# Fetching the first weight slabs of the output phase one phase earlier, and feeding its first step pass by pass

## The chip, the cores and the metric

The kernel runs on one core of a Trainium2 chip. The metric is the device time of one execution in microseconds (us), and the time of a kernel is the median of several executions. One execution is recorded by the hardware profiler; its rows are what is read here. The engines are TensorE (PE in the rows), VectorE (DVE), ScalarE (ACT), GpSimd (POOL) and SyncE (SP), which issues the transfers.

## What is computed

The reference is one inference step of a hybrid recurrent decoder of two layers, for a prompt group (512 tokens) and a sample group (8 sequences of 4 tokens) that share the weights; in the kernel they are 544 columns. Cut to what matters here:

```python
def _block(x, ..., w_out, norm2_w, w_gate_up, w_down):
    ...
    mix = jnp.concatenate([y_ml, y_gd, y_hg], axis=-1).astype(dt)      # 1024 features
    x = x + jnp.einsum('bte,ed->btd', mix, w_out)                      # 1024 x 1024
    h2 = _rmsnorm(x, norm2_w).astype(dt)
    gate, up = jnp.split(jnp.einsum('btd,df->btf', h2, w_gate_up), 2, axis=-1)
    x = x + jnp.einsum('btf,fd->btd', jax.nn.silu(gate) * up, w_down)
    return x, C, n, m, S_gd, new_buf, S_hg
```

## The kernel before

Each layer is a row of phases: input projection, preparation, the recurrence over the prompt's four chunks, the sample group's step (the sample phase, `chunk_phase` with `c` None), and the output phase (`output_phase`: `w_out`, gate and up, down). Each phase is a block in which every engine has its own straight program; engines meet only at counted semaphores, and at a barrier at the end of each phase. There is no scheduler: the order on each engine is the order in which the code is written.

**Products.** Features lie on the 128 partitions, tokens along the row. A weight slab is 128 x 512, and `h` has KT = 8 tiles of 128 x 544. A product in f32 is made of three passes: weights and activations are each split into a high part (a cast, done by ScalarE) and a low part (the difference, done by VectorE), and TensorE adds high x high, high x low and low x high into one bank:

```python
def three_passes(pe, out, wH, wL, hH, hL, first, last):
    pe.matmul(out, wH, hH, start=first, stop=False)
    pe.matmul(out, wH, hL, start=False, stop=False)
    return pe.matmul(out, wL, hH, start=False, stop=last)
```

They are lines 332, 333 and 334 in the rows. A group of 512 output features takes 8 steps (k = 0 to 7), one slab each; a step feeds 8 banks (4 feature tiles, 2 token halves of 272 columns), so it is 24 matmuls. `feature_group` writes a group.

**Slabs.** `Slabs` holds 8 slots. `load` (line 367) has SyncE wait until the slot's former slab was split, then fetch 256 KB; `high` (line 372) is ScalarE's cast, which waits for the load and until the slot's former high and low parts were used by TensorE; `low` (line 376) is VectorE's subtraction. The activation tiles are split the same way by `h.high` (line 434) and `h.low` (line 438).

**The start of the output phase.** `w_out` has OUT = 2 groups, so 16 slabs; SyncE issues the loads of both once the barrier has let it in. ScalarE casts three `h` tiles, then alternates slab and `h` tile; VectorE follows, after 11 semaphore additions that mark slots and banks as free (`all_split` is 8 of them). TensorE makes 8 additions of its own (`all_free`) and starts when slab 0 and tile 0 are both split. Then come 11 gate and up groups and two down groups of 22 steps. Among the gate loads SyncE issues the stores of the sample group's states.

In the sample phase SyncE loads the stored states and stores the prompt's; after its last issue (line 965) it waits for those stores and has nothing else to do. GpSimd has no part in the output phase.

Of the kernel before, what the change touches and what calls it, by code (L numbers as in the profile page):

```python
# [20 lines left out]
F32 = mybir.dt.float32  # L21
F32R = mybir.dt.float32r
U32 = mybir.dt.uint32
ALU = mybir.AluOpType
# [3 lines left out]
P = 128  # L28
# [3 lines left out]
HALF = TOK // 2  # L32
# [5 lines left out]
KT = D // P  # L38
# [291 lines left out]
# [7 lines that stand above are left out]
def rows_of(w, one, k, cols):  # L337

    return w[one, k * P:(k + 1) * P, cols].rearrange("o p n -> (o p) n")
# [47 lines left out]
HALF_OF = (slice(0, HALF), slice(HALF, TOK))  # L387
# [63 lines left out]
            behind(k - 1)  # L451


def feature_group(pe, m, sig, slabs, h, n, g, h_base=None):


    for k in range(KT):
        slabs.wait(pe, k, n)
        if h_base is not None:
            pe.wait_ge(sig["h_split"], h_base + k + 1)  # L460
        for b in range(8):
            t, half = b // 2, b % 2
            if k == 0:
                pe.wait_ge(sig["first_banks_read" if b < 4 else "last_banks_read"], 4 * g + b % 4 + 1)
            tile = slice(t * P, (t + 1) * P)
            mm = three_passes(pe, m.bank[b][:, 0:HALF], slabs.highs[:, k, tile], slabs.lows[:, k, tile],
                              h.highs[:, k, HALF_OF[half]], h.lows[:, k, HALF_OF[half]], k == 0, k == KT - 1)
            if k == KT - 1:
                mm.then_inc(sig["bank_done"], 1)
            elif b == 7:  # L470
                mm.then_inc(slabs.used(k), 1)
# [475 lines left out]
def store_head(sp, d, l, st, who, h, sig):  # L947

    one = bass.ds(l, 1)
    odd = h % 2  # L950
    half, pair = slice(64 * odd, 64 * odd + 64), h // 2
    seqs = slice(odd, odd + 1) if who == "p" else slice(0, NSEQ)
    sp.dma_start(d[who + "_S"][one, :, h].rearrange("o b k v -> k (o b) v"), st["S_gd"][:, h]
                 ).then_inc(sig["state_stored"], 16)
    sp.dma_start(d[who + "_C"][one, :, h].rearrange("o b k v -> k (o b) v"),
                 st["C_ml"][half, pair, seqs, 0:DKM]).then_inc(sig["state_stored"], 16)
    sp.dma_start(d[who + "_n"][one, :, h].rearrange("o b (k x) -> k (o b) x", x=1),
                 st["C_ml"][half, pair, seqs, DKM:]).then_inc(sig["state_stored"], 16)
    sp.dma_start(d[who + "_H"][one, :, h].rearrange("o b k v -> k (o b) v"), st["S_hg"][half, pair, seqs]
                 ).then_inc(sig["state_stored"], 16)  # L960


def store_maxima(sp, d, l, who, last_m, sig):

    sp.dma_start(d[who + "_m"][bass.ds(l, 1)].rearrange("o b h -> (o b) h"), last_m
                 ).then_inc(sig["state_stored"], 16)


def store_states(sp, m, d, l, st, who, last_m, sig):

    for h in range(H):
        store_head(sp, d, l, st, who, h, sig)
    store_maxima(sp, d, l, who, last_m, sig)
# [5 lines left out]
def chunk_phase(nc, m, st, nseq, c, d=None, l=None, prompt=None):  # L979
# [115 lines left out]
    with phase(nc) as (sig, block):  # L1095
        if sample:
            @block.sync
            def _(sp):

                load_states(sp, m, d, l, st, sig)  # L1100
                store_states(sp, m, d, l, prompt, "p", m.mcol[P - 1:P, :], sig)
                sp.wait_ge(sig["state_stored"], STORES)

        @block.scalar
        def _(act):
# [1708 lines left out]
            ml_state(CHUNKS - 1)  # L2814


def output_phase(nc, m, d, l, st):


    one = bass.ds(l, 1)  # L2820
    OUT, UP = D // 512, FF // 256
# [8 lines left out]
    def slot_fill(e):  # L2830

        return e % SLOTS, (DOWN0 if e % SLOTS < KT else 0) + e // SLOTS
# [17 lines left out]
    with parts, phase(nc) as (sig, block):  # L2850
        def tensor(shape, dtype):
            return parts.enter_context(m.tensor(shape, dtype))

        slabs = Slabs(sig, m.down_slab, tensor([SLOTS, 512], F32R), tensor([SLOTS, 512], F32R))
        h = Moving(sig, m.hT, tensor([KT, TOK], F32R), tensor([KT, TOK], F32R))
        first = (tensor([TOK], F32R), tensor([TOK], F32R))

        def act_parts(k):

            return (first[0][:, :], first[1][:, :]) if k == 0 else (h.highs[:, k % KT], h.lows[:, k % KT])  # L2860

        @block.sync
        def _(sp):
            with sp.Fori(0, OUT) as j:
                for k in range(KT):
                    slabs.load(sp, k, j, rows_of(d["w_out"], one, k, bass.ds(j * 512, 512)))
            w = d["w_gate_up"].rearrange("l p (g n) -> l p g n", g=2)

            def load_group(j, ks):
                for k in ks:  # L2870
                    slabs.load(sp, k, OUT + j, w[one, k * P:(k + 1) * P, :, bass.ds(j * 256, 256)]
                               .rearrange("o p g n -> (o p) g n"))

            load_group(0, range(KT))
            store_head(sp, d, l, st, "s", 0, sig)
            load_group(1, range(4))
            store_head(sp, d, l, st, "s", 1, sig)
            load_group(1, range(4, KT))
            store_head(sp, d, l, st, "s", 2, sig)
            load_group(2, range(4))  # L2880
            store_head(sp, d, l, st, "s", 3, sig)
            store_maxima(sp, d, l, "s", m.mcol_s[DSEQ - 1:SAMP:DSEQ, :], sig)
            load_group(2, range(4, KT))
            with sp.Fori(3, UP) as j:
                load_group(j, range(KT))
            with sp.Fori(0, 2) as j:
                for k in range(FT):
                    s, n = slot_fill(k)
                    slabs.load(sp, s, n + 2 * j, rows_of(d["w_down"], one, k, bass.ds(j * 512, 512)))
            sp.wait_ge(sig["state_stored"], STORES)  # L2890

        def first_gate_group(pe):

# [31 lines left out]

        @block.tensor
        def _(pe):
            slabs.all_free(pe)
            feature_group(pe, m, sig, slabs, h, 0, 0, h_base=0)
            feature_group(pe, m, sig, slabs, h, 1, 1)  # L2930
            first_gate_group(pe)
            with pe.Fori(OUT + 1, DOWN0) as g:
                feature_group(pe, m, sig, slabs, h, g, g)
            with pe.Fori(0, 2) as j:
                for k in range(FT):
                    s, n = slot_fill(k)
                    slabs.wait(pe, s, n + 2 * j)
                    pe.wait_ge(sig["act_split"], FT * j + k + 1)
                    for b in range(8):
                        t, half = b // 2, b % 2  # L2940
                        if k == 0:
                            pe.wait_ge(sig["first_banks_read" if b < 4 else "last_banks_read"],
                                       4 * j + 4 * DOWN0 + b % 4 + 1)
                        tile = slice(t * P, (t + 1) * P)
                        high, low = (x[:, HALF_OF[half]] for x in act_parts(k))
                        mm = three_passes(pe, m.bank[b][:, 0:HALF], slabs.highs[:, s, tile], slabs.lows[:, s, tile],
                                          high, low, k == 0, k == FT - 1)
                        if k == FT - 1:
                            mm.then_inc(sig["bank_done"], 1)
                        elif b == 7:  # L2950
                            mm.then_inc(slabs.used(s), 1)

        def down(split, tile, evac, more):

# [14 lines left out]
        def _(act):  # L2969
            def high(k, n):  # L2970
                first = isinstance(n, int) and n == 0
                slabs.high(act, k, n, freed=(sig["bank_done"], 8 * n) if k == KT - 1 and not first else None)
# [17 lines left out]
                    act.wait_ge(sig["first_banks_read"], 4 * g + b + 5)  # L2990
                    act.activation(silu[:, b, :], silu[:, b, :], ACT.Silu).then_inc(sig["gate_silu"], 1)  # L2991

            for k in range(3):
                h.high(act, k, wait=False)
            for k in range(KT):
                high(k, 0)
                if k + 3 < KT:
                    h.high(act, k + 3, wait=False)
            for k in range(KT):
                high(k, 1)  # L3000
            def moving(k):
# [50 lines left out]
        def _(dve):  # L3052
            def low(s, n):
                slabs.low(dve, s, n)
# [39 lines left out]
                    x = m.act[:, bass.ds(2 * (g - OUT) + b // 2, 1), HALF_OF[b % 2]].rearrange("p o n -> p (o n)")  # L3094
                    dve.tensor_tensor(x, silu[:, b, :], x, ALU.mult).then_inc(sig["products"], 1)

            slabs.all_split(dve)
            dve.sem_inc(sig["first_banks_read"], 4)
            dve.sem_inc(sig["last_banks_read"], 4)
            dve.sem_inc(sig["products"], 4)  # L3100
            for k in range(3):
                h.low(dve, k)
            for k in range(KT):
                low(k, 0)
                if k + 3 < KT:
                    h.low(dve, k + 3)
            for k in range(6):
                low(k, 1)
            add(0, 0)
# [189 lines left out]
```

## Time and profile before

| what | value |
|---|---|
| time, median of 3 runs | 1882.0 us (1879.62 to 1887.36) |
| profiled execution | 1880.19 us, of which the span of its instructions is 1878.4 us |
| TensorE busy | 1728.2 us, 92% of the span |
| TensorE's granted clock, mean | 0.966 of full |
| VectorE, ScalarE, GpSimd busy | 969.6, 834.8, 99.4 us |
| bytes read from memory | 121.5 MB, 70 GB/s together with those written |

Busy is the time in which an engine has an instruction under way; "idle before, releaser" names what an engine had waited for. The median stands 1.8 us above the profiled execution.

### The profile page before, as it was taken

How to read it: one execution, taken by the hardware profiler on the slowest of the kernel's cores; microseconds unless marked ns; L12 is line 12 of the kernel's file. 1: busy time of each engine (PE TensorE's matmuls, PEld its weight loads, DVE VectorE, ACT ScalarE, POOL GpSimd, SP SyncE). 2: the span in 40 equal slices, each digit the busy share in tenths (PEclk: the TensorE clock that was granted, in tenths of full speed). 3: DMA queues.
4: the chain of work that ended last, by engine and by line, in shares of the span. 5: the costliest groups of instructions: out<-in, count | busy, mean ns of one | idle time of the engine just before them, and what ended most of it. 6: DMA issues, size and time to landing. Idle time of an engine off the chain costs nothing. (4 is left out here: it accounts for less than half of the span.)

```text
span 1878.4 us, 35801 instructions
## 1 busy us (share of the span) xinstructions
PE 1728.2 (92%) x13452; PEld 1658.4 (88%) x13452; DVE 969.6 (52%) x2140; ACT 834.8 (44%) x1861; POOL 99.4 (5%) x171
## 2 busy tenths in 40 slices
PE   5999978887899999999979999789779999999998
PEld 4999968776799999999979998688659999999997
DVE  5365356766653334454453932676665544445353
ACT  5234644666343333334342455466553433333343
POOL 0020110003000000000000110100120000000000
PEclk8999999997899999999989999999889999999998
DMA  4321100004475332322043210000136733233211
GB/s 158 110 85 41 46 4 1 1 1 77 140 100 132 89 86 87 106 79 79 0 142 92 81 57 1 5 1 1 48 70 151 116 98 89 84 89 110 74 46 48
DMA packets 128709, 132.83 MB, mean 71 GB/s; under 512 B 32630, under 2 KB 95522, under 8 KB 128584
## 3 DMA queue, kind: packets, MB, share of 16 engines
q1 hardware_dynamic: 128584, 131.22, 26.4%
q8 instruction: 71, 1.16, 0.3%
q14 instruction: 54, 0.44, 0.1%
HBM read 121.53 MB, written 9.66 MB: 70 GB/s over the span
## 5 line engine op out<-in xcount | busy, mean ns | idle before, releaser
L332 PE MATMUL bank<-arena 128*128 128x272 f32 (+4 forms) x3488 | 1011.3, 290 | 20.9 <-DVE arena L376 14.9
L334 PE MATMUL bank<-arena 128*128 128x272 f32 (+4 forms) x3488 | 1008.5, 289 | 0.0
L333 PE MATMUL bank<-arena 128*128 128x272 f32 (+4 forms) x3488 | 1004.0, 288 | 0.0
L332 PEld LDWEIGHTS bank<-arena 128*128 128x128 f32 (+1 forms) x3488 | 652.4, 187 | 26.3 <-DVE arena L376 14.6
L333 PEld LDWEIGHTS bank<-arena 128*128 128x128 f32 (+1 forms) x3488 | 653.6, 187 | 3.0 <-issue 2.1
L334 PEld LDWEIGHTS bank<-arena 128*128 128x128 f32 (+1 forms) x3488 | 653.3, 187 | 0.9
L376 DVE TENSOR_TENSOR arena<-sbuf,arena 128x512 fp32r<-128x512 f32 x296 | 201.1, 689 | 303.3 <-ACT arena L372 303.3
L372 ACT CAST arena<-sbuf 128x512 fp32r<-128x512 f32 x296 | 180.3, 618 | 328.9 <-PE bank L334 318.5
L3062 DVE TENSOR_TENSOR arena<-sbuf,arena 128x544 fp32r<-128x544 f32 x88 | 63.8, 725 | 132.7 <-ACT arena L2986 132.7
L2986 ACT CAST arena<-sbuf 128x544 fp32r<-128x544 f32 x88 | 56.9, 647 | 156.1 <-PE bank L334 151.1
L372 ACT CAST arena<-arena 128x512 fp32r<-128x512 f32 (+1 forms) x128 | 77.7, 622 | 108.5 <-PE bank L334 100.0
L376 DVE TENSOR_TENSOR arena<-arena 128x512 fp32r<-128x512 f32 (+1 forms) x128 | 87.3, 702 | 74.6 <-ACT arena L372 74.1
L741 DVE COPY sbuf<-bank 128x260 f32<-128x260 f32 (+9 forms) x96 | 30.3, 371 | 118.4 <-PE bank L334 118.4
L2577 DVE COPY_PREDICATED arena<-sbuf,bank 128x256 f32<-128x256 uint32 x48 | 23.3, 486 | 74.1 <-PE bank L2053 74.1
L753 DVE SCALAR_TENSOR_TENSOR sbuf<-sbuf 128x512 f32<-128x512 f32 x72 | 57.7, 802 | 2.6
L2053 PE MATMUL bank<-arena 128*128 128x128 f32 x384 | 54.4, 285 | 4.8 <-ACT arena L2286 4.4
L3082 DVE TENSOR_TENSOR sbuf<-bank,sbuf 128x272 f32<-128x272 f32 x88 | 33.7, 439 | 47.6 <-PE bank L334 47.6
L2053 PEld LDWEIGHTS bank<-arena 128*128 128x128 f32 x384 | 46.5, 191 | 11.3 <-ACT arena L2286 11.2
L2991 ACT ACTIVATE sbuf<-sbuf 128x272 f32<-128x272 f32 x88 | 33.5, 432 | 48.2 <-DVE sbuf L3082 48.2
L1984 PE MATMUL bank<-sbuf,arena 128*128 128x128 f32 x272 | 42.6, 281 | 12.8 <-DVE arena L2577 4.8
L2045 PE MATMUL bank<-arena 128*128 128x128 f32 x384 | 51.5, 277 | 2.8 <-ACT arena L2275 2.3
L2045 PEld LDWEIGHTS bank<-arena 128*128 128x128 f32 x384 | 46.6, 192 | 4.7 <-ACT arena L2275 4.7
(388 smaller groups left out, 1805.7 us busy)
## 6 DMA issues: line engine op xcount, KB each, us to landing
sbuf<-in_w_gate_up SPq DMA_DIRECT2D x176, 256.0 KB, 3.1
arena<-in_w_in SPq DMA_DIRECT2D x96, 256.0 KB, 2.9
sbuf<-in_w_down SPq DMA_DIRECT2D x88, 256.0 KB, 2.7
arena<-in_w_in SPq DMA_DIRECT2D x32, 260.0 KB, 2.6
sbuf<-in_w_out SPq DMA_DIRECT2D x32, 256.0 KB, 4.1
sbuf<-in_state_gdn_S SPq DMA_DIRECT2D x8, 512.0 KB, 6.4
out_s_S<-sbuf SPq DMA_DIRECT2D x8, 512.0 KB
arena<-in_x_prompt SPq DMA_DIRECT2D x4, 512.0 KB, 7.3
```

The costliest lines, as they stand in the source:

```text
L332: pe.matmul(out, wH, hH, start=first, stop=False)
L333: pe.matmul(out, wH, hL, start=False, stop=False)
L334: return pe.matmul(out, wL, hH, start=False, stop=last)
L372: act.copy(self.highs[:, s, 0:width], self.raw[:, s, 0:width]).then_inc(self.sig[f"slot{s}_high"], 1)
L376: dve.tensor_tensor(self.lows[:, s, 0:width], self.raw[:, s, 0:width], self.highs[:, s, 0:width].bitcast(F32), ALU.subtract).then_inc(self ...
L753: dve.scalar_tensor_tensor(out=acc[b], in0=src, scalar=w, in1=acc[b], op0=ALU.mult, op1=ALU.add).then_inc(sig[f"conv{b}"], 1)
L1984: mm = pe.transpose(bank[:, base + k * P:base + (k + 1) * P], src(k), ident)
L2045: mm = pe.matmul(B0[:, h * T:(h + 1) * T], A[c % 2][:, h], x[:, h], start=True, stop=True)
L2053: mm = pe.matmul(B0[:, h * T:(h + 1) * T], Y[:, h], twice(p1[:, h]), start=True, stop=True)
L2986: act.copy(act_parts(e % FT)[0], m.act[:, e % FT]).then_inc(sig["act_high"], 1)
L3062: dve.tensor_tensor(low, m.act[:, e % FT], high.bitcast(F32), ALU.subtract).then_inc(sig["act_split"], 1)
L3082: dve.tensor_tensor(silu[:, b, :], m.bank[b][:, 0:HALF], rstd[:, HALF_OF[b % 2]], ALU.mult).then_inc(sig["first_banks_read"], 1)
```

## The change

The eight slabs of the first `w_out` group are no longer fetched in the output phase but at the end of the sample phase's transfers, into memory that the sample phase does not use (the prompt's columns of `mlF` and `hgF`, `ahead`). The sample phase ends only when they have landed. In the output phase ScalarE and VectorE split them from there, alternating with the `h` tiles from the first on, and SyncE begins with the second group's eight slabs. The first step (k = 0) goes through all eight banks with high x high, then all with high x low, then all with low x high (`first_products`), each pass behind its own wait; TensorE's 8 additions stand behind it, and VectorE's 11 additions are made by GpSimd.

```diff
-def feature_group(pe, m, sig, slabs, h, n, g, h_base=None):
-    for k in range(KT):
+def feature_group(pe, m, sig, slabs, h, n, g, h_base=None, begin=0):
+    for k in range(begin, KT):
...
                 store_states(sp, m, d, l, prompt, "p", m.mcol[P - 1:P, :], sig)
+                for k in range(KT):
+                    sp.dma_start(ahead(m, k), rows_of(d["w_out"], bass.ds(l, 1), k, slice(0, 512))
+                                 ).then_inc(sig["ahead_loaded"], 16)
                 sp.wait_ge(sig["state_stored"], STORES)
+                sp.wait_ge(sig["ahead_loaded"], 16 * KT)
...
+def ahead(m, k):
+    return (m.mlF if k < 4 else m.hgF)[:, k % 4, 0:512]
...
-            with sp.Fori(0, OUT) as j:
-                for k in range(KT):
-                    slabs.load(sp, k, j, rows_of(d["w_out"], one, k, bass.ds(j * 512, 512)))
+            for k in range(KT):
+                sp.dma_start(slabs.raw[:, k, :], rows_of(d["w_out"], one, k, slice(512, 1024))
+                             ).then_inc(sig[f"slot{k}_loaded"], 16)
...
+            for k in range(KT):
+                sp.sem_inc(sig[f"slot{k}_loaded"], 16)
...
+        def first_products(pe):
+            def products(w, x):
+                for b in range(8):
+                    mm = pe.matmul(m.bank[b][:, 0:HALF], w[:, 0, b // 2 * P:(b // 2 + 1) * P], x[:, 0, HALF_OF[b % 2]],
+                                   start=w is slabs.highs and x is h.highs, stop=False)
+                return mm
+            pe.wait_ge(sig["h_high"], 1)
+            pe.wait_ge(sig["slot0_high"], 1)
+            products(slabs.highs, h.highs)
+            pe.wait_ge(sig["h_split"], 1)
+            products(slabs.highs, h.lows)
+            slabs.wait(pe, 0, 0)
+            products(slabs.lows, h.highs).then_inc(slabs.used(0), 1)
...
         @block.tensor
+            first_products(pe)
             slabs.all_free(pe)
-            feature_group(pe, m, sig, slabs, h, 0, 0, h_base=0)
+            feature_group(pe, m, sig, slabs, h, 0, 0, h_base=0, begin=1)
...
+        @block.gpsimd
+            slabs.all_split(pool)
+            pool.sem_inc(sig["first_banks_read"], 4)
+            pool.sem_inc(sig["last_banks_read"], 4)
+            pool.sem_inc(sig["products"], 4)
...
         @block.scalar
-            for k in range(3):
-                h.high(act, k, wait=False)
             for k in range(KT):
-                high(k, 0)
-                if k + 3 < KT:
-                    h.high(act, k + 3, wait=False)
+                h.high(act, k, wait=False)
+                act.copy(slabs.highs[:, k, :], ahead(m, k)).then_inc(sig[f"slot{k}_high"], 1)
...
         @block.vector
-            slabs.all_split(dve)
-            dve.sem_inc(sig["first_banks_read"], 4)
-            dve.sem_inc(sig["last_banks_read"], 4)
-            dve.sem_inc(sig["products"], 4)
-            for k in range(3):
+            for k in range(KT):
                 h.low(dve, k)
-            for k in range(KT):
-                low(k, 0)
-                if k + 3 < KT:
-                    h.low(dve, k + 3)
+                dve.wait_ge(sig[f"slot{k}_high"], 1)
+                dve.tensor_tensor(slabs.lows[:, k, :], ahead(m, k), slabs.highs[:, k, :].bitcast(F32), ALU.subtract
+                                  ).then_inc(sig[f"slot{k}_split"], 1)
```

Where the instructions stand now. ScalarE at the start of the output phase, before (L434 casts an `h` tile, L372 a slab, L1248 is the sample phase's last copy):

```order
L1248 COPY sbuf<-bank 128x4x32
L111 UNCONDITIONAL_BRANCH
L2968 UNCONDITIONAL_BRANCH
L434 CAST arena<-sbuf 128x544 x3
L372 CAST arena<-sbuf 128x512
L434 CAST arena<-sbuf 128x544
```

and now (L3030 casts a slab that was fetched ahead):

```order
L1252 COPY sbuf<-bank 128x4x32
L111 UNCONDITIONAL_BRANCH
L3003 UNCONDITIONAL_BRANCH
L434 CAST arena<-sbuf 128x544
L3030 CAST arena<-sbuf 128x512
L434 CAST arena<-sbuf 128x544
L3030 CAST arena<-sbuf 128x512
```

The cast of slab 0 moved from fourth to second place.

SyncE, the difference from the end of the sample phase on (L965 is the last store of the prompt's states, L367 a load into a slot; the waits are not shown):

```order
 L965 DMA out_p_m<-sbuf 1x4
-L111 UNCONDITIONAL_BRANCH
-L2862 UNCONDITIONAL_BRANCH
-L2864 UNCONDITIONAL_BRANCH
-L2864 ISA
-L367 ISA
-L367 DMA sbuf<-in_w_out 128x512
...
+L1103 ISA
+L1103 DMA sbuf<-in_w_out 128x512
...
+L111 UNCONDITIONAL_BRANCH
+L2871 UNCONDITIONAL_BRANCH
+L2874 ISA
+L2874 DMA sbuf<-in_w_out 128x512
```

Eight loads of `w_out` (L1103) now stand ahead of the phase's end (L111), and the eight behind it (L2874) are the second group's.

TensorE, the difference at the same place (L2907 is the matmul of `first_products`):

```order
-L2926 UNCONDITIONAL_BRANCH
...
+L2953 UNCONDITIONAL_BRANCH
+L2907 MATMUL bank<-arena 128x272 x24
+L332 MATMUL bank<-arena 128x272
+L333 MATMUL bank<-arena 128x272
+L334 MATMUL bank<-arena 128x272
```

The first step's 24 matmuls are one run of L2907; the triples of L332, L333 and L334 begin with k = 1.

## Rows read from the trace of the kernel before

**Rows 1.** The page: busy times (1), and loads of `w_out` with time to landing (6)
```profile
PE 1728.2 (92%) x13452; PEld 1658.4 (88%) x13452; DVE 969.6 (52%) x2140; ACT 834.8 (44%) x1861; POOL 99.4 (5%) x171
...
sbuf<-in_w_out SPq DMA_DIRECT2D x32, 256.0 KB, 4.1
```

**Rows 2.** TensorE's waits, 478 to 925 us: us in total, times, longest
```profile
PE bank L332 <- DVE arena L376: 6.7, 1, 6.7
PE bank L332 <- ACT sbuf L3022: 0.5, 1, 0.5
PE bank L332 <- DVE arena L3062: 0.4, 1, 0.4
```

**Rows 3.** Timeline, TensorE, layer 1: start us, us, instruction, [idle before <- releaser]
```profile
466.66 6.50 PE L1834 MATMUL bank<-arena 128*128 128x512 f32 x14
...
477.35 0.40 PE L1872 MATMUL bank<-sbuf,arena 32*128 32x32 f32 x4 [0.59 <-DVE sbuf L1328]
484.49 0.59 PE L332 MATMUL bank<-arena 128*128 128x272 f32 x1 [6.74 <-DVE arena L376]
484.88 0.43 PE L333 MATMUL bank<-arena 128*128 128x272 f32 x1
...
489.64 0.43 PE L333 MATMUL bank<-arena 128*128 128x272 f32 x1
...
490.06 0.29 PE L332 MATMUL bank<-arena 128*128 128x272 f32 x1
...
501.13 0.29 PE L333 MATMUL bank<-arena 128*128 128x272 f32 x1
```

**Rows 4.** The same, TensorE, layer 2
```profile
1406.60 0.59 PE L332 MATMUL bank<-arena 128*128 128x272 f32 x1 [7.62 <-DVE arena L376]
```

**Rows 5.** The same, ScalarE, layer 1
```profile
479.59 1.74 ACT L434 CAST arena<-sbuf 128x544 fp32r<-128x544 f32 x3 [2.52 <-PEq L115]
483.09 0.62 ACT L372 CAST arena<-sbuf 128x512 fp32r<-128x512 f32 x1 [1.77 <-DMA sbuf<-in_w_out]
```

**Rows 6.** The same, VectorE, layer 1
```profile
480.92 2.00 DVE L438 TENSOR_TENSOR arena<-sbuf,arena 128x544 fp32r<-128x544 f32 x3 [2.77 <-ACT arena L434]
483.74 0.69 DVE L376 TENSOR_TENSOR arena<-sbuf,arena 128x512 fp32r<-128x512 f32 x1 [0.83 <-ACT arena L372]
484.35 0.72 DVE L438 TENSOR_TENSOR arena<-sbuf,arena 128x544 fp32r<-128x544 f32 x1
```

**Rows 7.** The same, ScalarE, layer 2
```profile
1400.92 1.74 ACT L434 CAST arena<-sbuf 128x544 fp32r<-128x544 f32 x3 [2.62 <-PEq L115]
```

**Rows 8.** The same, SyncE's issues around the phase's end, layer 1
```profile
457.50 0.30 SPq L965 DMA_DIRECT2D out_p_m<-sbuf  x1
...
480.34 12.83 SPq L367 DMA_DIRECT2D sbuf<-in_w_out  x16
```

**Rows 9.** Waits of SyncE's queue over the whole span
```profile
SPq L367 <- DVE arena L376: 813.5, 292, 28.3
...
SPq L111 <- DMA out_p_m<-sbuf: 12.3, 2, 6.3
```

**Rows 10.** Windows: PE, PEld, DVE, ACT, POOL busy; granted clock, DMA share, GB/s
```profile
479.50:480.00 0.50, 0.00 (x0) 0.00 (x0) 0.00 (x0) 0.41 (x1) 0.00 (x0) 0.74 0.00 0
484.49:489.98 5.49, 5.49 (x24) 5.49 (x25) 4.80 (x8) 4.33 (x9) 0.00 (x0) 0.50 0.96 291
1406.60:1411.58 4.98, 4.98 (x22) 4.98 (x23) 4.98 (x9) 4.98 (x10) 0.00 (x0) 0.50 1.00 355
```

**Rows 11.** All engines in order of time as the sample phase begins
```profile
430.44 0.20 ACT L1127 COPY arena<-sbuf 32x16 f32<-32x16 f32 x1 [1.26 <-PEq L115]
430.48 0.71 DVE L1334 TENSOR_SCALAR arena<-sbuf 128x2 f32<-128x2 f32 x1 [5.51 <-PEq L115]
```

**Rows 12.** TensorE in order of time, input phase of layer 2
```profile
953.82 0.59 PE L332 MATMUL bank<-arena 128*128 128x272 f32 x1
...
957.62 0.29 PE L333 MATMUL bank<-arena 128*128 128x272 f32 x1
```

More of the change, by code:

```diff
@@ L2951, in _ @@
                             mm.then_inc(slabs.used(s), 1)
+        @block.gpsimd
+        def _(pool):
+            slabs.all_split(pool)
+            pool.sem_inc(sig["first_banks_read"], 4)
+            pool.sem_inc(sig["last_banks_read"], 4)
+            pool.sem_inc(sig["products"], 4)
         def down(split, tile, evac, more):
@@ L3095, in product @@
                     dve.tensor_tensor(x, silu[:, b, :], x, ALU.mult).then_inc(sig["products"], 1)
-            slabs.all_split(dve)
-            dve.sem_inc(sig["first_banks_read"], 4)
-            dve.sem_inc(sig["last_banks_read"], 4)
-            dve.sem_inc(sig["products"], 4)
-            for k in range(3):
+            for k in range(KT):
                 h.low(dve, k)
-            for k in range(KT):
-                low(k, 0)
-                if k + 3 < KT:
-                    h.low(dve, k + 3)
+                dve.wait_ge(sig[f"slot{k}_high"], 1)
+                dve.tensor_tensor(slabs.lows[:, k, :], ahead(m, k), slabs.highs[:, k, :].bitcast(F32), ALU.subtract
+                                  ).then_inc(sig[f"slot{k}_split"], 1)
             for k in range(6):
```

## Prediction, on record before the changed kernel ran

> **What bounds the kernel now.** I read the page first: TensorE is busy 92% of the span, and no other engine is above 52% [rows 1]. A change elsewhere is therefore worth what it takes from TensorE's idle time or from its slow stretches. The view of waits for the first output phase shows how little idle time there is: one wait of 6.7 us at the start, and two of 0.5 and 0.4 us in the rest of more than 400 us [rows 2]. From its first matmul on the phase is one stream of TensorE, and what starts it sooner ends it sooner.
>
> The timeline shows that start. In layer 1 the sample phase's last matmuls end at 477.75 (477.35 + 0.40) and the first product stands at 484.49, after 6.74 us idle, released by VectorE's L376, the low part of slab 0 [rows 3]. In layer 2 the idle stretch is 7.62 us, up to 1406.60 [rows 4]. Followed back in layer 1: the low part began at 483.74, behind ScalarE's cast at 483.09, which had waited 1.77 us for the load of `w_out` [rows 5, 6]; SyncE had issued that load only at 480.34, after the barrier [rows 8]. ScalarE itself was in the phase at 479.59 [rows 5]. So of 6.74 us about 1.8 are the barrier, and most of the rest is one transfer's latency (median 4.1 us for such a load [rows 1]) and two splits behind it.
>
> The clock is the second thing to read. It falls at about 479.75, in the idle stretch (0.74 of full on average over 479.5 to 480.0), and the first 5.49 us of the phase run at the lower level, 1.2 GHz (0.50); layer 2 has 4.98 us of this [rows 10]. At that level the matmuls start 0.227 us apart ((489.64 - 484.88) / 21), at 2.4 GHz 0.126 us ((501.13 - 490.06) / 88) [rows 3]: each microsecond at the lower level loses 0.445 us.
>
> **The change, step by step.**
>
> *New start of TensorE.* It now waits for the high part of tile 0 and of slab 0. ScalarE enters at 479.59; three casts of a tile take 1.74 us and a single one 0.64, so they start 0.55 apart [rows 5]; the slab's cast is second, at 480.14, and takes 0.62, so 480.76. From a split's end to the matmul it releases takes 0.06 (483.74 + 0.69 = 484.43, then 484.49) [rows 3, 6]. TensorE starts at 480.82 instead of 484.49: 3.67 us. Layer 2: 1400.92 + 0.55 + 0.62 + 0.06 = 1402.15 instead of 1406.60 [rows 4, 7]: 4.45 us. **Together 8.1 us.**
>
> *The passes behind it.* At the lower level eight matmuls take 1.8 us. The second pass wants the tile's low part at 482.6; ScalarE's cast ends at 480.23, VectorE needs 0.06 + 0.72 [rows 6], so 481.0. The third wants the slab's low part at 484.4; it is there at about 481.6 (0.64 for VectorE to come to it, 0.69 for itself). At the full clock the passes come at 481.8 and 482.8, and both are still covered. Step 1 is wanted at 486.3 (or 483.8); VectorE needs about 1.25 us for a pair (0.64 for a tile, as (2.00 - 0.72) / 2, and 0.61 for a slab, 483.74 to 484.35) [rows 6], so its pair is ready at 482.9, and every later step widens this, since a step is 3.0 us of TensorE.
>
> *Cost of the additions.* VectorE's 11 cost it time: in the output phase it starts 1.33 us behind ScalarE, in the sample phase's entry 0.04 [rows 5, 6, 11], so 0.12 us each. Had they stayed, the tile's low part would come at 481.64, still ahead of 482.6: the move to GpSimd is worth nothing by itself. GpSimd must bring the first of its 11 before 484.4 and is otherwise idle; if it took four times as long per addition, slot 1's would be there by 480.6. TensorE's 8 additions lay under the wait; now they stand behind the first step. At 0.12 each they are 0.96 us per layer if they stop the array, nothing if its queue runs ahead of it. I take nothing: every group of the phase begins with eight bank waits in the same queue, and in all the phase these left 0.9 us of idle time [rows 2]. I keep 0 to 1.9 us in both layers together for the range.
>
> *The loads that move.* SyncE's last issue in the sample phase is at 457.50 and its wait for the stores ends 6 us later [rows 8, 9]; the eight new issues cost 0.80 each (12.83 / 16), so 6.4, and the last lands 4.1 later, near 468.3 [rows 1, 8]. The phase ends at 477.75 at the earliest: 9 us of cover. Nothing else is queued behind them on SyncE. The second group's loads are now issued 9th to 16th no longer but at once, by 486.8; ScalarE wants slot 0 at 488.4 (479.59 + 16 x 0.55), its load is there by 485. Later loads wait for slots, not slots for loads (292 waits for L376, 813.5 us [rows 9]), so they move up with TensorE.
>
> *The clock.* I leave the stretch at the lower level as long as before, since the idle stretch, 3.07 us from 477.75 to 480.82, still contains the moment at which the clock fell, 479.75 [rows 3, 10]. Bounds: if it did not fall at all, 2.44 + 2.22 = 4.7 us more are won (0.445 x 5.49 and 4.98). In the input phase of layer 2 the stream is at the lower level for only 3.8 us, 953.82 to 957.62 [rows 12]; that length here would win 1.3. The other way, if the level rose at the same time as before, the 8.1 us by which the stream starts sooner would all be at the lower level: 3.6 us lost.
>
> **Sum.** 8.1 us from the profiled execution's 1880.19 gives 1872.1; from the median, 1.8 higher, 1873.9 us, 0.43% less. A measurement of this kernel can tell about 0.5% from no change, 9.4 us, so the likeliest result is a real but small gain that falls just short of that.
>
> **The rivals.**
> - *The clock pays too.* The idle stretch becomes 3.1 and about 3.2 us where it was 6.7 and 7.6, so the level may stay up, or come back sooner. For it: the short stretch of [rows 12]. Against it: the fall came only 2 us after TensorE's last matmul. 9.4 to 12.8 us won: 1872.6 to 1869.2. Chance 0.22.
> - *The clock takes part of it back.* The level rises at the same time as before although the stream starts sooner, so that more of the stream runs at 1.2 GHz: 4.5 us won, 1877.5; with the additions also in the way, 1879.4. Chance 0.15.
> - *Passing through the banks keeps the clock down.* The first step now changes bank at each matmul. If this left gaps so that the step did not help the level to rise, its 24 matmuls would be at the lower level in addition, 24 x (0.227 - 0.126) = 2.4 us a layer, so 3.3 us won in all: 1878.7. Against it: L1834 also changes bank at each of its 14 matmuls and is one stream of 6.50 us with no idle time in it [rows 3]. Chance 0.05. The Trainium skill ("TensorE: Matmul & The Clock Gate", section "A second HAM failure mode: psum-queue depth-cycling") tells of a kernel in which cycling through PSUM banks made TensorE idle for short moments and its clock go up and down; the trace does not agree for L1834, whose stretch has no such gaps.
> - *The loads hold the phase's end.* SyncE must now see eight loads landed before the barrier. If they were served one after the other at 4.1 us behind the stores' end at 463.8, they would land at 496.6, 18.9 us after TensorE's end; over two layers some 38 us later, less 8.1: 1912. It decides where the last lands after about 478; 2.2 us more per load than I count. Against it: 16 loads of the same kind were issued within 12.83 us, and the stores' wait is short. Chance 0.03, and the only way I see to slower by over 0.5%.
> - *The gain is given back later in the phase*, by loads or stores that meet at a new time: 1882. The 0.9 us of other waits speaks against it. Chance 0.05.
>
> The forecast itself, 6.9 to 9.4 us won (1872.6 to 1875.1), has 0.50. Of this half about a fifth comes out above the 9.4 us once the scatter of two medians is added.
>
> **How the numbers follow.** Faster by over 0.5%: 0.22 and 0.10, so 0.32. Slower: 0.03. Within 0.5%: 0.65. The range leaves out the slower rival, the gain given back and the last of the clock's gift: 1869.5 to 1878.8, which takes in 4.66 us more for the clock on one side and 3.6 us plus part of the additions on the other.
>
> **What the changed profile would show.** TensorE's idle time before its first product 3.1 us in both layers, released by ScalarE's cast and no longer by VectorE; no wait between the passes or before step 1; the slab's cast second on ScalarE, 0.55 us after its entry; VectorE starting 0.1 us after ScalarE's first cast ends; the eight loads landed about 9 us before the phase's end; a stretch of about 5 us at the lower level. I would be wrong if a wait stood between step 0 and step 1 (the additions), if the barrier ended later than 1.8 us after TensorE (the loads, or GpSimd's entry), or if the level's stretch changed by more than 3 us.

## Result and the profile after

| | before | changed |
|---|---|---|
| time, median (10 runs each) | 1882.05 us | 1874.21 us (1873.2 to 1878.44) |
| profiled execution | 1880.19 us | 1873.20 us |
| span | 1878.4 us | 1871.4 us |

The ratio is 0.9954, 95% interval 0.9944 to 0.9965: a gain of 0.46%. Forecast were 1873.9 us and 0.43%.

TensorE's waits in the output phase of layer 1, to be read against [rows 2] (columns: us in total, times, longest):

```profile
engine line waited for: us in total, times, longest us
PE bank L2907 <- ACT arena L3030: 3.1, 1, 3.1
PE bank L332 <- ACT sbuf L3054: 0.5, 1, 0.5
PE bank L332 <- DVE arena L3094: 0.5, 1, 0.5
```

The long wait is 3.1 us where it was 6.7, and it now ends with ScalarE's cast of slab 0 (L3030), not with VectorE's low part. The two short ones stayed. The timeline has both starts and what follows them (TensorE; start, us, instruction, idle before it), against [rows 3, 4]:

```profile
477.49 0.40 PE L1876 MATMUL bank<-sbuf,arena 32*128 32x32 f32 x4 [0.59 <-DVE sbuf L1332]
481.03 5.78 PE L2907 MATMUL bank<-arena 128*128 128x272 f32 x24 [3.14 <-ACT arena L3030]
486.61 0.41 PE L332 MATMUL bank<-arena 128*128 128x272 f32 x1
...
1395.47 0.40 PE L1876 MATMUL bank<-sbuf,arena 32*128 32x32 f32 x4 [0.59 <-DVE sbuf L1332]
1399.11 5.78 PE L2907 MATMUL bank<-arena 128*128 128x272 f32 x24 [3.24 <-ACT arena L3030]
1404.68 0.43 PE L332 MATMUL bank<-arena 128*128 128x272 f32 x1
```

The 24 matmuls of the first step are merged into one row, so nothing stands idle between the three passes, and L332 follows with no idle note: TensorE's eight additions between the two cost nothing. The other engines show why the passes find their operands ready (layer 1, ScalarE and then VectorE), against [rows 5, 6]:

```profile
479.72 0.64 ACT L434 CAST arena<-sbuf 128x544 fp32r<-128x544 f32 x1 [2.52 <-PEq L115]
480.27 0.61 ACT L3030 CAST arena<-sbuf 128x512 fp32r<-128x512 f32 x1
...
480.40 0.73 DVE L438 TENSOR_TENSOR arena<-sbuf,arena 128x544 fp32r<-128x544 f32 x1 [2.12 <-ACT arena L434]
481.04 0.68 DVE L3132 TENSOR_TENSOR arena<-sbuf,arena 128x512 fp32r<-128x512 f32 x1
481.64 0.72 DVE L438 TENSOR_TENSOR arena<-sbuf,arena 128x544 fp32r<-128x544 f32 x1
```

The tile's low part is there at 481.13, the slab's at 481.72; at 0.227 us a matmul the second and third pass want them at 482.8 and 484.7. SyncE's issues and its wait in the sample phase, against [rows 8, 9]:

```profile
456.80 0.30 SPq L965 DMA_DIRECT2D out_p_m<-sbuf  x1
457.32 6.53 SPq L1103 DMA_DIRECT2D sbuf<-in_w_out  x8
479.86 4.37 SPq L2874 DMA_DIRECT2D sbuf<-in_w_out  x8
```

```profile
SPq L111 <- PEq L111: 8.5, 1, 8.5
SPq L1106 <- DMA sbuf<-in_w_out: 5.9, 1, 5.9
```

The issues end at 463.85, the wait for their landing (L1106) is 5.9 us, and then SyncE waits another 8.5 us at the phase's end (L111) for TensorE. The cover is 8.5 us (9.9 in layer 2), where 9 were forecast. The windows, with the granted clock third from last, against [rows 10]:

```profile
core 0: us, PE busy (x) PEld busy (x) DVE busy (x) ACT busy (x) POOL busy (x), PEclk, DMA share, GB/s
480.00:480.50 0.50, 0.00 (x0) 0.00 (x0) 0.10 (x1) 0.50 (x2) 0.00 (x0) 0.55 0.00 0
481.03:486.88 5.85, 5.85 (x26) 5.85 (x27) 5.85 (x11) 5.85 (x12) 0.00 (x0) 0.50 0.89 278
486.88:487.38 0.50, 0.50 (x6) 0.50 (x6) 0.50 (x2) 0.50 (x2) 0.00 (x0) 1.00 1.01 373
1399.11:1405.06 5.95, 5.95 (x26) 5.95 (x27) 5.95 (x11) 5.95 (x12) 0.00 (x0) 0.50 0.85 251
1405.06:1405.56 0.50, 0.50 (x6) 0.50 (x5) 0.50 (x2) 0.50 (x2) 0.00 (x0) 1.00 0.97 369
```

The clock still falls in the idle stretch, and the first 5.85 and 5.95 us of the products run at 1.2 GHz, as against 5.49 and 4.98 before. The level rose 3.10 and 6.52 us sooner than before (at 486.88 instead of 489.98, at 1405.06 instead of 1411.58), nearly as much as the start moved.

**Where the 7.0 us of span come from.** Layer 1's first product comes 3.46 us sooner: 3.60 less idle time, less 0.14 by which TensorE reached this point later. Layer 2's comes 7.49 us sooner (1406.60 to 1399.11): its idle time shrank by 4.38 and TensorE reached it 3.11 sooner, so 0.35 of layer 1's gain was lost on the way, 0.16 of it by layer 1's longer stretch at 1.2 GHz (0.36 x 0.445). At the end 6.99 are left: 0.43 of the last 0.50 lost is layer 2's longer stretch at 1.2 GHz (0.97 x 0.445). Of the 8.0 us by which idle time shrank, 0.6 thus went to the clock, 0.14 had been lost before the change acts, and 0.26 is not assigned.

### The profile page after: what moved, and what is told of

Its sections match the earlier page's. It is cut to its first block and busy times, and to the rows that moved or that the text cites. A ratio compares the mean times of both kernels' runs of the same rounds, so it can differ in the third digit from the quotient of the medians.

```text
span 1871.4 us, 35789 instructions
## 1 busy us (share of the span) xinstructions
PE 1729.9 (92%) x13452; PEld 1660.1 (89%) x13452; DVE 968.7 (52%) x2140; ACT 833.5 (45%) x1861; POOL 99.6 (5%) x171
## 5 line engine op out<-in xcount | busy, mean ns | idle before, releaser
L332 PE MATMUL bank<-arena 128*128 128x272 f32 (+4 forms) x3472 | 1004.6, 289 | 6.7 <-ACT sbuf L599 4.2
L334 PE MATMUL bank<-arena 128*128 128x272 f32 (+4 forms) x3472 | 1002.1, 289 | 0.0
L333 PE MATMUL bank<-arena 128*128 128x272 f32 (+4 forms) x3472 | 997.6, 287 | 0.0
L332 PEld LDWEIGHTS bank<-arena 128*128 128x128 f32 (+1 forms) x3472 | 647.6, 187 | 11.8 <-issue 7.6
L333 PEld LDWEIGHTS bank<-arena 128*128 128x128 f32 (+1 forms) x3472 | 648.8, 187 | 3.0 <-issue 2.1
L334 PEld LDWEIGHTS bank<-arena 128*128 128x128 f32 (+1 forms) x3472 | 648.5, 187 | 0.9
L376 DVE TENSOR_TENSOR arena<-sbuf,arena 128x512 fp32r<-128x512 f32 x280 | 190.4, 689 | 299.5 <-ACT arena L372 299.5
L372 ACT CAST arena<-sbuf 128x512 fp32r<-128x512 f32 x280 | 170.5, 618 | 323.6 <-PE bank L334 323.5
L372 ACT CAST arena<-arena 128x512 fp32r<-128x512 f32 (+1 forms) x128 | 77.9, 623 | 108.8 <-PE bank L334 100.1
```

Of the source, the lines that this page charges most:

```text
L372: act.copy(self.highs[:, s, 0:width], self.raw[:, s, 0:width]).then_inc(self.sig[f"slot{s}_high"], 1)
L376: dve.tensor_tensor(self.lows[:, s, 0:width], self.raw[:, s, 0:width], self.highs[:, s, 0:width].bitcast(F32), ALU.subtract).then_inc(self ...
```

## Experiments

Ratios are to the kernel before, with their 95% interval; runs sent together share its runs.

**One part alone: the passes.** The kernel before, with `first_products` for its first step.

```diff
             slabs.all_free(pe)
-            feature_group(pe, m, sig, slabs, h, 0, 0, h_base=0)
+            first_products(pe)
+            feature_group(pe, m, sig, slabs, h, 0, 0, h_base=0, begin=1)
```

> The kernel before with one part of the change alone: the first step goes through the banks pass by pass; loads, order of the splits and additions stay. If the gain comes from the early loads (my theory), TensorE still waits for slab 0's load and only the low parts leave its path: first product at about 483.9 in layer 1 instead of 484.49, 0.6 us per layer, 1.2 us in all, 1880.8, ratio 0.9994. If the passes alone were the gain (rival), about 1874.

Measured: 1880.4 us, ratio 0.9993 (0.9981 to 1.0004). TensorE's rows in layers 1 and 2:

```profile
484.20 4.53 PE L2896 MATMUL bank<-arena 128*128 128x272 f32 x24 [6.06 <-ACT arena L372]
...
1405.87 5.78 PE L2896 MATMUL bank<-arena 128*128 128x272 f32 x24 [6.15 <-ACT arena L372]
```

The idle stretch ends with slab 0's high part and is 6.06 instead of 6.74 us, 6.15 instead of 7.62. Alone, the passes take VectorE out of the path; the load stays in it. The layer 2 stretch shrank by more than 0.6 since that load happened to be quicker. So most of the gain must lie in the early loads, as the theory has it; the next run has them without the passes.

**The other part: early loads, the first step in triples.**

```diff
-            first_products(pe)
             slabs.all_free(pe)
-            feature_group(pe, m, sig, slabs, h, 0, 0, h_base=0, begin=1)
+            feature_group(pe, m, sig, slabs, h, 0, 0, h_base=0)
```

> The changed kernel with the first step in triples again (a bank gets its three passes one after the other), everything else as changed. Theory: TensorE waits for slab 0's low part, which VectorE had ready at 481.72 in the changed kernel's trace, so it starts 0.75 us later per layer, idle 3.9 and 4.0 us; 1.5 us in all, 1875.7, 6.4 us under before. Rival that the order of the passes through the banks keeps the clock down: then this kernel has a shorter stretch at 1.2 GHz after its start and is not slower than the changed one.

Measured: 1878.76 us, ratio 0.9976 (0.9965 to 0.9987).

```profile
477.76 0.40 PE L1876 MATMUL bank<-sbuf,arena 32*128 32x32 f32 x4 [0.59 <-DVE sbuf L1332]
482.06 0.59 PE L332 MATMUL bank<-arena 128*128 128x272 f32 x1 [3.89 <-DVE arena L3131]
...
1398.66 0.41 PE L1876 MATMUL bank<-sbuf,arena 32*128 32x32 f32 x4 [0.59 <-DVE sbuf L1332]
1402.96 0.59 PE L332 MATMUL bank<-arena 128*128 128x272 f32 x1 [3.89 <-DVE arena L3131]
```

The starts are as expected, 0.75 and 0.65 us more idle time than in the changed kernel: of the 7.98 us of idle time that the whole change took away, 6.58 go with the early loads alone. The rival fails. The stretch at 1.2 GHz behind the start is shorter (4.98 and 5.67 us), but only because the start lies later in it: in layer 1 the clock is at the lower level from 480.21 to 487.04, 6.8 us, and in the changed kernel from 480.05 to 486.88, as long. The time is not as expected: it is 0.0022 of 1882, or 4.1 us, above the changed kernel's where 1.4 is direct. In its trace layer 2's L1876 comes 920.9 us after layer 1's; in the changed kernel it is 918.0. The later start explains 0.75 of these 2.9 us, the program between is the same. The windows over the part between show the rest, first the changed kernel, then this one:

```profile
500.00:1375.00 875.00, 819.09 (x6420) 794.03 (x6419) 445.58 (x989) 384.84 (x849) 48.97 (x83) 0.97 0.26 67
```

```profile
500.00:1375.00 875.00, 819.78 (x6392) 794.97 (x6391) 444.94 (x986) 384.82 (x849) 48.81 (x83) 0.96 0.26 67
```

The granted clock is lower on average, with 28 fewer matmuls in the same time. The executions differ in the same way: of this kernel's twelve, the four with a mean granted clock of 0.967 or more took 1874.0 to 1876.3 us, the eight at 0.964 and 0.965 took 1876.9 to 1880.0. In this trace, then, the excess goes with more time at 1.2 GHz in phases that the change does not touch.

**The same delay without the triples, and a longer one.** 6 and 16 additions between TensorE's wait for slab 0 and its first product.

```diff
             pe.wait_ge(sig["slot0_high"], 1)
+            for _ in range(6):
+                pe.sem_inc(sig["spare_additions"], 1)
             products(slabs.highs, h.highs)
```

> The changed kernel with 6 additions between TensorE's wait for slab 0's high part and its first product, so that the product starts about 0.7 us later (6 x 0.12) and the passes stay as changed. The triples' run started 0.75 us later too and lost 4.6 us against the changed kernel where 1.5 was the direct cost. If the other 3 us come from where the rest of the program then lies against the clock's falls and rises, this kernel loses them as well: about 1878. If they come from the triples themselves, it loses 1.5 us: 1875.7.

> As the run with 6 additions, but 16: about 1.9 us later in each layer, 3.8 us direct: 1878.0 if time follows the start alone. If the clock answers to where the program lies, the loss is not in proportion to that of 6 additions, 1876 to 1882, and the stretches at 1.2 GHz ahead of layer 2's output phase differ in length from those of the changed kernel.

Measured: with 6, 1876.28 us, ratio 0.9972 (0.9963 to 0.9981), idle stretches 3.85 us in both layers; with 16, 1879.24 us, ratio 0.9985 (0.9975 to 0.9996), 5.46 and 5.49 us. TensorE in layer 1, with 6 and with 16:

```profile
486.83 5.78 PE L2907 MATMUL bank<-arena 128*128 128x272 f32 x24 [3.85 <-ACT arena L434]
```

```profile
487.69 5.07 PE L2907 MATMUL bank<-arena 128*128 128x272 f32 x24 [5.46 <-ACT arena L434]
```

As ratios, the loss against the changed kernel is 3.4 us (1.3 direct) and 5.8 us (4.6 direct), beside 4.1 us (1.4 direct) for the triples. So nothing suggests that the triples' run lost by the order of its passes: a delay of the same size costs about the same in the changed order, as far as the intervals tell. The three losses exceed their direct part by 2.1, 1.2 and 2.7 us, each about as much as the two intervals leave open. From layer 1's L1876 to layer 2's the two traces have 918.8 and 918.8 us, 0.1 more and 1.5 less than their delays of 0.71 and 2.32 would give. Single executions differ by this much, as the next run shows.

**The additions back on VectorE.**

```diff
-        @block.gpsimd
-        def _(pool):
-            slabs.all_split(pool)
-            pool.sem_inc(sig["first_banks_read"], 4)
...
+            slabs.all_split(dve)
+            dve.sem_inc(sig["first_banks_read"], 4)
...
             for k in range(KT):
                 h.low(dve, k)
```

> The changed kernel with the 11 additions back on VectorE. Theory: VectorE starts about 1.3 us after ScalarE, its first low part comes at about 481.8 where the second pass wants it at 482.9, so TensorE's start and time stay: 1874.2, ratio to before 0.9954 again, start of TensorE within 0.1 us. Rival: GpSimd's share is part of the gain, then TensorE idles between its first two passes and the kernel is 1 to 2 us slower.

Measured: 1873.71 us, ratio 0.9955 (0.9941 to 0.9969). Its rows, TensorE and then VectorE in layer 1:

```profile
482.01 0.40 PE L1876 MATMUL bank<-sbuf,arena 32*128 32x32 f32 x4 [0.59 <-DVE sbuf L1332]
485.55 4.59 PE L2907 MATMUL bank<-arena 128*128 128x272 f32 x24 [3.14 <-ACT arena L3023]
...
485.57 0.73 DVE L438 TENSOR_TENSOR arena<-sbuf,arena 128x544 fp32r<-128x544 f32 x1 [2.77 <-ACT arena L434]
```

VectorE starts 1.33 us behind ScalarE (484.24), and TensorE's idle stretch is 3.14 us all the same: the move to GpSimd is worth nothing, as priced. TensorE's program is that of the changed kernel, and so is its idle stretch, yet in layer 1 the clock is back at 2.4 GHz 2.99 us after the first product where that kernel had 5.85 (in layer 2 it takes 5.77):

```profile
485.55:488.54 2.99, 2.99 (x13) 2.99 (x14) 2.97 (x5) 2.99 (x7) 0.00 (x0) 0.50 0.88 297
488.54:489.00 0.46, 0.46 (x6) 0.46 (x5) 0.46 (x2) 0.46 (x2) 0.00 (x0) 1.00 0.59 178
```

This trace also shows the scatter. The program up to here is that of the changed kernel, yet TensorE reaches L1876 4.5 us later (482.01 against 477.49). The windows from 0 to 460 us tell why, first the changed kernel, then this one:

```profile
0.00:460.00 460.00, 393.50 (x3070) 368.87 (x3070) 259.04 (x644) 231.25 (x597) 50.61 (x88) 0.95 0.20 54
```

```profile
0.00:460.00 460.00, 395.61 (x3015) 371.64 (x3016) 255.27 (x639) 230.60 (x594) 50.60 (x88) 0.93 0.19 54
```

The granted clock averages 0.93 instead of 0.95, and 55 fewer matmuls were done by 460 us. This profiled execution took 1878.28 us where the median of the same kernel is 1873.71.

**How much cover the early loads have.** Four, and sixteen, more loads of the same slabs into the same places ahead of the eight, waited for in rounds of at most eight.

```diff
+                for i in range(4):
+                    sp.dma_start(ahead(m, i % KT), rows_of(d["w_out"], bass.ds(l, 1), i % KT, slice(0, 512))
+                                 ).then_inc(sig["ahead_loaded"], 16)
+                    if i % KT == KT - 1 or i == 4 - 1:
+                        sp.wait_ge(sig["ahead_loaded"], 16 * (i + 1))
                 for k in range(KT):
                     sp.dma_start(ahead(m, k), rows_of(d["w_out"], bass.ds(l, 1), k, slice(0, 512))
```

> The changed kernel with four more loads of 256 KB ahead of the eight, into the same places, waited for before the eight are issued. Theory: in the changed kernel's trace the eight had landed at about 470, the phase's last work ended at 478.3, so about 8 us of cover; four loads and their landing cost about 3.3 + 3 to 4 us, the last lands at 476 to 478: no change, ratio to before 0.9954, wait of SyncE still ends before TensorE's last matmul. Rival that the loads hold the phase's end already: each microsecond shows, so 12 to 14 us more.

> As the run with four more loads, but sixteen, in two rounds of eight that are waited for, then the eight. 2 x (6.5 + 6.1) = 25 us later than 470, so the last lands near 495 where the phase could have ended at 478.3: the phase's end waits 17 us in each layer, and the kernel takes about 34 us more than the changed one: 1908, ratio to before 1.014. This checks that the loads can hold the barrier at all and that the cover is some 8 us.

Measured: four more, 1875.96 us, ratio 0.9967 (0.9955 to 0.9978); sixteen more, 1895.46 us, ratio 1.0084 (1.0059 to 1.0109). SyncE in layer 1 of the run with four:

```profile
458.55 3.23 SPq L1103 DMA_DIRECT2D sbuf<-in_w_out  x4
469.60 5.12 SPq L1108 DMA_DIRECT2D sbuf<-in_w_out  x8
```

The last issue ends at 474.72 and its landing is waited for during 4.2 us, until 478.9. That is 0.4 us after TensorE ends (478.52), not before it as expected, and the idle stretch is 3.33 us: in layer 1 four more loads just use the cover up. In layer 2 SyncE still waits 4.0 us for TensorE, and the idle stretch is 3.14 us. As ratios this kernel lost 2.4 us against the changed one, although its starts are hardly later: an excess like that of the runs with a delay, without one. With sixteen the idle stretch is 11.71 and 12.57 us, here in layer 1:

```profile
494.25 5.35 PE L2912 MATMUL bank<-arena 128*128 128x272 f32 x24 [11.71 <-ACT arena L3035]
```

So the loads can hold the barrier and turn the gain round, but in the changed kernel they don't. The expected 34 us were too many: the barrier came 8.6 and 9.3 us later, not 17, because the two rounds took 20.3 us in layer 1 (461.99 to 482.31) and the eight behind them 9.0, where 25 and 12.4 had been priced.

**Many additions behind the first step.** 48 more after TensorE's eight.

> The changed kernel with 48 more additions on TensorE behind its 8, after the first step. If the additions run ahead of the array in TensorE's queue, 56 of them at 0.12 us are 6.7 us of which about 3 to 4 lie beside the first step's matmuls: an idle stretch of about 3 us before step 1, time 6 us more than the changed kernel, 1880. If they wait for the array, 6.7 us of idle time in each layer and 1887.6. If they cost far less than on VectorE, nothing.

Measured: 1890.86 us, ratio 1.0047 (1.0029 to 1.0064).

```profile
481.11 5.78 PE L2907 MATMUL bank<-arena 128*128 128x272 f32 x24 [3.14 <-ACT arena L3032]
491.73 0.57 PE L332 MATMUL bank<-arena 128*128 128x272 f32 x1 [4.85 <-issue]
```

The stretch before step 1 is 4.85 us, in both layers. At VectorE's 0.12 us, 56 additions are 6.7 us, so they began about 1.9 us before the array was through; eight, 1.0 us, vanish in that. At the 0.145 us that 16 additions cost in the run above (2.32 / 16) it is 3.3 us. Neither expected case was met: the stretch lies between the 3 us and the 6.7 us. The kernel lost 17 us, though, not twice 4.85. Behind the second idle stretch the products ran at 1.2 GHz again, for 5.44 and 5.58 us (granted clock 0.50 from 491.73 to 497.17 and from 1416.60 to 1422.18); with 0.445 of that, the two are 14.6 us, beside 14.3 by which the profiled execution is longer than the changed kernel's.

**Slab 0's high part on VectorE.** It is idle when the phase begins.

```diff
             for k in range(KT):
                 h.high(act, k, wait=False)
-                act.copy(slabs.highs[:, k, :], ahead(m, k)).then_inc(sig[f"slot{k}_high"], 1)
+                if k > 0:
+                    act.copy(slabs.highs[:, k, :], ahead(m, k)).then_inc(sig[f"slot{k}_high"], 1)
...
+            dve.tensor_copy(slabs.highs[:, 0, :], ahead(m, 0)).then_inc(sig["slot0_high"], 1)
             for k in range(KT):
                 h.low(dve, k)
```

> The changed kernel with the cast of slab 0 on VectorE, which is idle as the phase begins, beside ScalarE's cast of tile 0. If the second cast is what TensorE waits for, its first product comes 0.5 us sooner in each layer, idle 2.6 and 2.7 us. The time then falls by 1.0 us to 1873.2; if the clock's stretches elsewhere fall otherwise for a program that is 0.5 us ahead, as I suspect from the triples' run, it can as well be 1 to 4 us worse.

Measured: 1872.0 us, ratio 0.9945 (0.9931 to 0.9959), the lowest of all. Layer 2, VectorE and then TensorE:

```profile
1399.77 0.43 DVE L3130 CAST arena<-sbuf 128x512 fp32r<-128x512 f32 x1 [1.47 <-PEq L115]
...
1400.44 0.82 PE L2907 MATMUL bank<-arena 128*128 128x272 f32 x2 [2.53 <-ACT arena L434]
```

VectorE's cast takes 0.43 us and is through before ScalarE's of tile 0, which now releases TensorE within 0.06 us; the idle stretches are 2.63 and 2.53 us, 0.5 and 0.7 less. That is the direct gain of 1.2 us; whether the kernel beats the changed one cannot be told, since the intervals overlap. In layer 1 the clock fell only at 485.56, 1.06 us after the first product, and 3.4 and 3.3 us of the products ran at 1.2 GHz.

**Filling the idle stretch.** Useless matmuls of constants around the barrier, first six of 128 x 256 on the changed kernel, then fewer or smaller ones on the kernel of the run just above. In the rows each of them counts as two instructions. The edit of the smaller filling:

```diff
+def fill(pe, m, bank, times, n=256):
+    for _ in range(times):
+        pe.matmul(bank[:, 0:n], m.c("ones"), m.const[:, 0:n], start=True, stop=True)
...
             mm.then_inc(sig["mix_turned"], 1)
+            fill(pe, m, H1, 1, 256)
...
+            fill(pe, m, m.bank[7], 2, 256)
             first_products(pe)
```

> The changed kernel plus useless matmuls on TensorE around the barrier: one before the sample phase's last four, two behind them, three at the start of the output phase, each of 128 x 256 columns of constants into a bank that is written anew afterwards. If the short idle stretch is what makes the clock fall, this keeps it at 2.4 GHz and gives back up to 2.4 us per layer: down to 1869.4. If the matmuls stand in the way of the barrier or of the first product, or the clock falls all the same, 1874 to 1876.

> Slab 0's cast on VectorE, as in the run that had it, plus a smaller filling of TensorE's idle stretch: one useless matmul of 128 x 256 behind the sample phase's last, two at the start of the output phase. The first filling cost about 1.2 us per layer in a later barrier and first product and spared the clock's fall in layer 2 (3.3 us for the first step instead of 5.8). If the smaller one spares the fall as well without the cost: 1868 to 1870. If it is too little, 1872 like the kernel without it.

> As the run with the smaller filling, but spread: one of 128 x 128 between the sample phase's last two sets of four, one of 128 x 256 behind them, three of 128 x 128 at the start of the output phase. If how evenly TensorE is kept busy decides, this one keeps 2.4 GHz more often: 1868 to 1870; if not, 1872; if its matmuls delay the last transposes, up to 1874.

Measured: 1875.96 us, ratio 0.9970 (0.9957 to 0.9984), for the six; 1874.11, 0.9968 (0.9956 to 0.9981), for the smaller filling; 1873.21, 0.9963 (0.9950 to 0.9977), for the spread one. The six in layer 2:

```profile
1399.71 1.13 PE L2826 MATMUL bank<-sbuf 128*128 128x256 f32 x4
1402.36 1.53 PE L2826 MATMUL bank<-sbuf 128*128 128x256 f32 x6 [1.52 <-PEq L115]
1403.63 3.28 PE L2915 MATMUL bank<-arena 128*128 128x272 f32 x24
```

and the window over the useless matmuls behind the barrier and the first step:

```profile
1402.36:1406.91 4.55, 4.55 (x32) 4.33 (x33) 3.91 (x7) 4.55 (x9) 0.00 (x0) 1.00 0.65 203
```

The clock stayed at 2.4 GHz (1.00), and the first step took 3.28 us instead of 5.78. But from L1847 to the first product there are 7.7 us (1395.92 to 1403.63) where the changed kernel has 6.5 (1392.58 to 1399.11), and in layer 1, where 8.3 us passed, the clock was at the lower level for part of the first step all the same. The smaller fillings had first steps of 4.0 to 4.4 us, beside 4.7 to 4.8 without any, and put the first product off by about 1 us. None shows a gain: the six stand at 0.9970 beside 0.9954 without them, the other two at 0.9968 and 0.9963 beside 0.9945, with intervals that overlap.

## Why the prediction was right, and where it was off

- **The start of TensorE, 3.67 and 4.45 us sooner.** The idle stretch shrank by 3.60 and 4.38. The term for a release was too small: 0.06 us was read from a release by VectorE, while 0.15 passed between ScalarE's cast (480.27 + 0.61) and the product (481.03). The engine is not the reason, since ScalarE's cast of the tile released the product within 0.06 us in the run with slab 0's cast on VectorE; what makes the difference stays open. The rest of the chain held: the cast 0.55 us behind the first one.
- **The passes cover the low parts.** Shown: no idle time within or behind the first step, also with VectorE 1.33 us late.
- **The additions.** GpSimd's move is worth nothing, shown by the run with them on VectorE. TensorE's eight cost nothing, and the run with 48 more shows the limit, at about 2 us of cover.
- **The loads' landing.** Forecast near 468.3, read 469.8 (463.85 + 5.9), since landing took 5.9 us instead of the page's median of 4.1. The cover was 8.5 us and 9.9 in layer 2; four more loads used it up in layer 1, and sixteen held the barrier. The rival's bound of 2.2 us more per load does not come out of the prediction's own figures, which give 1.2 ((478 - 468.3) / 8).
- **The clock.** Forecast unchanged. In the profiled execution the stretch at 1.2 GHz behind the start was 0.36 and 0.97 us longer, 0.6 us lost. That it stayed nearly as long is in part luck. The prediction argued from the fall alone, which did stay in the idle stretch, and had the moment of the rise only in its bounds; with the same idle stretch of 3.14 us the run with the additions on VectorE had 2.99 and 5.77 us. The 4.66 us that the range takes in for the clock would reach 1869.2, not 1869.5.
- **The sum.** 8.1 us forecast, 7.0 between the two profiled executions. That the median meets the forecast to 0.3 us is closer than the terms are: the difference of the medians, 7.8 us, is 0.85 above that of the profiled executions.
- **The rivals.** The clock's gift did not come: with an idle stretch of 3.1 us it fell none the less. The loads held nothing. Cycling through the banks did not keep the clock down: it was back at 2.4 GHz 5.85 and 5.95 us after the start, the lower level lasted 6.8 us in layer 1 with the triples too, and a delay in the new order cost about what the triples cost. Here the Trainium skill's case of TensorE idling between matmuls when it cycles through PSUM banks ("TensorE: Matmul & The Clock Gate", "A second HAM failure mode: psum-queue depth-cycling") does not arise: the trace does not agree, with 24 matmuls in one stream.

One thing stays open: whether the 2.1 and 2.7 us that the two runs with a start 0.7 us later lost beyond the direct part are scatter between executions or are brought about by the delay. In the triples' trace they go with time at 1.2 GHz in other phases. For scatter speaks that the run with four more loads lost 2.4 us with hardly any delay, and that the run with 16 additions took 1.5 us less from layer to layer than its delay would give; no run here decides it.

## What to carry to other kernels

Where every phase ends in a barrier, the first thing that the next phase needs from memory belongs into the transfers of the phase before, if these have slack; read the slack as the wait of the issuing queue at the barrier, here 8.5 us. A first step that goes pass by pass over all banks needs only the high parts of both operands to begin, and the time of the first passes then covers the preparation of the low parts; here that was worth 0.75 and 0.65 us of idle time. Price such a start as the chain of the engines behind the barrier, each link from a row, and give the clock a range of its own: behind the same idle stretch of 3.14 us the products ran at 1.2 GHz for 2.99 us in one case and 5.85 in another.

## What the runs showed of the hardware

- A semaphore addition is not free. With 11 of them ahead, VectorE's first split stands 1.33 us behind ScalarE's first cast, and VectorE without them is in the phase 0.03 to 0.04 us behind ScalarE (the run with slab 0's cast on VectorE), so they took 0.12 us each. On TensorE 6 took 0.71 us and 16 took 2.32, 0.12 and 0.145 us each.
- With useless matmuls around the barrier the granted clock stayed at 2.4 GHz over an idle stretch of 1.52 us in layer 2, and fell 0.5 us after one of the same length in layer 1 (at 483.10, the stretch ending at 482.56). The kernel did not get faster, since the first product came 1.2 and 1.8 us later.
- An idle stretch of TensorE of 2.63 us was enough for the clock to fall, there 1.06 us after TensorE had begun again.
- The same program in one execution and another reached the same instruction 4.5 us apart within the first 480 us, with the granted clock at 0.95 and 0.93 of full on average. An edit worth 1 us of 1880 cannot be told from its time here; its idle rows tell it.
- VectorE's cast of a 128 x 512 slab took 0.43 us, ScalarE's 0.61.
